# A hybrid attention and mixture-of-experts block: float32 gather for each pair of experts, earlier weight pieces, and a joined end of the last two pairs

### What does this kernel compute?

```python
def hier_moe(x, w_group, b_group, w_router, b_router, w_gate, w_up, w_down):
    ...
    # top-1 of 4 groups, top-2 of its 8 experts; tokens sorted by expert into blocks
    def expert_block(args):
        tok, w, e = args
        xb = xt[tok]
        hid = jax.nn.silu(xb @ w_gate[e]) * (xb @ w_up[e])
        return (hid @ w_down[e]) * w[:, None].astype(xb.dtype)
    ys = lax.map(expert_block, ...)
    out = jnp.zeros((n_tok, D), x.dtype).at[buf_tok].add(ys.reshape(-1, D))

def reference(...):
    ...
        x = x + jnp.einsum('bse,ed->bsd', y, w_out[l])
        x = x + hier_moe(rmsnorm(x, ffn_norm[l]), ...)
    return rmsnorm(x, final_norm)
```

### What was edited?

The gather is done for one pair (128 slots) instead of four experts (256 slots), in every pair, straight from `X2` in float32; `xs_hi` and `xs_lo` and the work that made them go. The expert outputs are added up in `ACC` instead of in `X2`. The space is used for four `ahead` buffers instead of two, and the first pair's pieces 14, 15, 12, 13, 9, 10 and 11 are issued among the loads of the second half of `w_out`. The last two pairs become one stage: gate and up of both are loaded first, then down of both. The wait for the token counts moves behind the first pair.

```diff
         X2 = proj[:, 0:T * D].rearrange("p (t c) -> p t c", t=T)
-        XS = proj[:, T * D:2 * T * D].rearrange("p (t c) -> p t c", t=T)
+        ACC = proj[:, T * D:2 * T * D].rearrange("p (t c) -> p t c", t=T)
+        ahead = [nc.alloc_sbuf_tensor_at(f"ahead{u}", [P, PIECE], F32, offset=at)[:, :]
+                 for u, at in enumerate((xt_at, xt_at + 4 * PIECE, proj_at + 4 * T * D, proj_at + 4 * (T * D + PIECE)))]

 # SyncE: the loads
+            def early_loads(k):
+                if k == 3:
+                    sp.wait_ge(o_done, len(UNITS))
+                    first_pair_piece(EP + 2)
+                    first_pair_piece(EP + 3)
+                    sp.wait_ge(xl_ready, 4)
+                    first_pair_piece(EP)
+                elif k == 4:
+                    sp.wait_ge(xl_ready, 8)
+                    first_pair_piece(EP + 1)
+                    sp.wait_ge(piece_used, OUT_PIECE + 8)
+                    first_pair_piece(9)
+                elif k == 5:
+                    first_pair_piece(10)
+                    first_pair_piece(11)
             for half in range(2):
                 for ch in range(OUT_CH):
                     for i in range(2):
                         load(OUT_PIECE + half * 8 + ch * 2 + i, ...)
+                        if half:
+                            early_loads(2 * ch + i)
+            for k in (0, 6, 1, 7, 2, 3, 8, 4, 5):
+                if k < FRONT_SLOTS:
+                    sp.wait_ge(piece_used, MOE_PIECE - FRONT_SLOTS + k + 1)
+                elif k == 4:
+                    sp.wait_ge(out_saved, 2 * OUT_CH)
+                first_pair_piece(k)

 # TensorE: the gather, and the order of a pair
-                return pe.matmul(banks[c % 4][:, 0:QUAD * SLOTS], half[:, tau, c:c + 127 * KC + 1:KC], disp[:, tau, :],
-                                 start=tau == 0 and half is XSH, stop=tau == T - 1 and half is XSL)
+                return pe.matmul(banks[c % 4][:, 0:2 * SLOTS], X2[:, tau, c:c + 127 * KC + 1:KC], disp[:, tau, :],
+                                 start=tau == 0, stop=tau == T - 1)
+            def whole_pair(pair, first=False):
+                gate_up(pair, first)
+                turn_hidden(pair)
+                down(pair, first, pair + 1)

 # TensorE: the last two pairs, a and b
+            def finish(a):
+                b = a + 1
+                gate_up(b, False, end=a)
+                ...                         # down of a, with the transposes of b's hidden part after its second step
+                down_block(a, 0)
+                scatter(a)
+                for n in range(1, 4):
+                    down_block(a, n)
+                    scatter_block(b, n - 1)
+                scatter_block(b, 3)
+            def one_round(r):
+                ...
+                a = (r + 1) * PAIRS - 2
+                gate_up(a, False)
+                turn_hidden(a)
+                ...
+                gather(a + 1, range(KC), NEXT_BANKS)

 # VectorE and ScalarE: no parts of x2; one save of 128x128 instead of 128x256 a chunk, in every pair
-            def rest_x2(ch, taus=range(T)):
-                ...
-                    dve.tensor_tensor(XSL[:, tau, c], X2[:, tau, c], XSH[:, tau, c].bitcast(F32),
-                                      ALU.subtract).then_inc(xs_lo_ready, 1)
-                    act.activation(XSH[:, tau, c], X2[:, tau, c], ACT.Copy).then_inc(xs_hi_ready, 1)
+            def whole_pair(pair, of_round, first=False):
+                before_pair(pair, of_round, first)
+                hidden(pair, pair * PAIR_PIECES + (MOE_PIECE + 16))
+                save_gather(pair + 1, NEXT_BANKS)
+                outputs(pair)
+                weigh(2 * (of_round + 1))
```

More of the change, by code:

```diff
@@ L40 @@
 PAIR_PIECES = 24
-QUAD = 4
-GROUPS = NE // QUAD
 ROUNDS = SEQ // SLOTS
@@ L198, in hybrid_block @@
         x_rest = [sem(f"x_rest{tau}") for tau in range(T)]
-        ahead_loaded = [sem(f"ahead_loaded{u}") for u in range(2)]
+        ahead_loaded = [sem(f"ahead_loaded{u}") for u in range(4)]
         slot_loaded = [sem(f"slot_loaded{n}") for n in range(EP)]
@@ L456, in hybrid_block @@
         rbias = proj[:, mo + 576:mo + 612]
[L460 to L467, removed]
+        xg = proj[:, mo:mo + KC * 2 * SLOTS].rearrange("p (c s) -> p c s", c=KC)
+        junk_out = proj[:, mo:mo + 2 * T * D // 2]
+        ahead = [nc.alloc_sbuf_tensor_at(f"ahead{u}", [P, PIECE], F32, offset=at)[:, :]
+                 for u, at in enumerate((xt_at, xt_at + 4 * PIECE, proj_at + 4 * T * D, proj_at + 4 * (T * D + PIECE)))]
+        AHEAD_PIECES = len(ahead)
         fgain = xt[:, 0:D]
@@ L560, in is_ahead @@
         def is_ahead(k, pair):
-            return isinstance(pair, int) and pair == 0 and EP <= k < EP + 2
+            return isinstance(pair, int) and pair == 0 and EP <= k < EP + AHEAD_PIECES
         def expert_piece(eng, k, pair):
@@ L569, in expert_piece @@
             before = MOE_PIECE // FRONT_SLOTS if k % EP < FRONT_SLOTS else 0
-            skipped = 1 if k % EP < 2 and not (isinstance(pair, int) and pair == 0) else 0
+            skipped = 1 if k % EP < AHEAD_PIECES and not (isinstance(pair, int) and pair == 0) else 0
             eng.wait_ge(slot_loaded[k % EP], 32 * pair + 16 * (before + k // EP + 1 - skipped))
@@ L637, in _, with pair_loads @@
                              wout_v[half, :, 4 * i:4 * i + 4, ch * NCH:(ch + 1) * NCH], NCH)
[L639 to L649, removed]
+                        if half:
+                            early_loads(2 * ch + i)
+            def pair_loads(e, pair):
+                for k in range(EP + AHEAD_PIECES if isinstance(pair, int) and pair == 0 else 0, PAIR_PIECES):
+                    if isinstance(pair, int) and pair == 1 and k < AHEAD_PIECES:
                         sp.wait_ge(piece_used, MOE_PIECE + k + 1)
@@ L653, in pair_loads @@
                     w, j = ((gate_v, up_v)[k // 2 % 2], k // 4) if k < 16 else (down_v, (k - 16) // 2)
[L654 to L658, removed]
                     sp.dma_start(expert_slot(k, pair),
                                  w[bass.ds(e + k % 2, 1), :, j * PIECE:(j + 1) * PIECE].rearrange("e p n -> (e p) n")
-                                 ).then_inc(ahead_loaded[k - EP] if is_ahead(k, pair) else slot_loaded[k % EP], 16)
+                                 ).then_inc(slot_loaded[k % EP], 16)
+            for k in (0, 6, 1, 7, 2, 3, 8, 4, 5):
[4 more added lines that the diff above has]
+                first_pair_piece(k)
             pair_loads(0, 0)
@@ L667, in _, with end_loads @@
             pair_loads(2, 1)
-            with sp.Fori(2, PAIRS - 1) as i:
+            def end_loads(e, a):
+                for at in range(2 * PAIR_PIECES):
+                    sp.wait_ge(piece_used, a * PAIR_PIECES + (MOE_PIECE - EP + at + 1))
+                    if at < 32:
+                        k = at % 16
+                        src = (gate_v, up_v)[k // 2 % 2][e + 2 * (at // 16) + k % 2, :, k // 4 * PIECE:(k // 4 + 1) * PIECE]
+                    elif at < 40:
+                        k = at - 32
+                        src = down_v[e + k % 2, :, k // 2 * PIECE:(k // 2 + 1) * PIECE]
+                    else:
+                        k = at - 40
+                        sp.dma_start(expert_slot(at, a).rearrange("p (c n) -> p c n", c=4),
+                                     down_cols_v[e + 2 + k % 2, :, :, k // 2 * NCH:(k // 2 + 1) * NCH]).then_inc(slot_loaded[at % EP], 16)
+                        continue
+                    sp.dma_start(expert_slot(at, a), src).then_inc(slot_loaded[at % EP], 16)
+            with sp.Fori(2, PAIRS - 2) as i:
                 pair_loads(2 * i, i)
-            pair_loads(NE - 2, PAIRS - 1, by_columns=True)
+            end_loads(NE - 4, PAIRS - 2)
             with sp.If(most > SLOTS):
                 for r in range(1, ROUNDS):
-                    with sp.Fori(0, PAIRS - 1) as i:
+                    with sp.Fori(0, PAIRS - 2) as i:
                         pair_loads(2 * i, i + r * PAIRS)
-                    pair_loads(NE - 2, (r + 1) * PAIRS - 1, by_columns=True)
-            last = sp.value_load(cnt_i[0:1, 1:2], min_val=PAIRS - 1, max_val=PAIRS * ROUNDS - 1)
-            sp.wait_ge(h_ready, last + 1)
+                    end_loads(NE - 4, (r + 1) * PAIRS - 2)
+            last = sp.value_load(cnt_i[0:1, 1:2], min_val=PAIRS - 2, max_val=PAIRS * ROUNDS - 2)
+            sp.wait_ge(h_ready, last + 2)
             sp.dma_start(fgain, final_norm.rearrange("(o d) -> o d", o=1).to_broadcast([P, D])).then_inc(fin_loaded, 16)
@@ L1144, in gather @@
                         for tau in range(T):
-                            for half in (XSH, XSL):
-                                last = gather_one(c, tau, half, banks)
+                            last = gather_one(c, tau, banks)
                         last.then_inc(gath_done, 1)
@@ L1156, in gather, with gather_one, gate_up @@
                         for c in chunks:
```

(178 more changed lines are left out.)

175 lines of the change are left out of this document (78 added, 97 removed).

### What did one profiled run look like?

How to read it: one execution, slowest core, us unless ns; L and a number is a source line. 1 busy time by engine, 2 the same in 40 slices (tenths; PEclk the granted TensorE clock), 3 DMA queues, 4 the chain that set the end, 5 groups by cost and what they waited for, 6 DMA issues and landing times.

```text
span 1582.2 us, 17736 instructions
## 1 busy us (share of the span) xinstructions
PE 1467.5 (93%) x6912; PEld 875.1 (55%) x6920; DVE 534.2 (34%) x800; ACT 376.7 (24%) x594; POOL 39.3 (2%) x58
## 2 busy tenths in 40 slices
PE   6999999977789997999999999999999999999996
PEld 5788888766568775435345435435435335335332
DVE  5854444366677754021121121121121121121113
ACT  5554354334343532101011011001001001001003
POOL 2000000120010000000000000000000000000000
PEclk9999999989799998999999999999999999999998
DMA  8555555502111258999999999999999999999996
GB/s 301 169 190 201 194 186 194 181 21 87 53 53 55 86 178 327 376 419 420 421 420 421 422 421 422 422 422 422 423 421 422 422 422 422 423 422 421 422 415 255
DMA packets 101562, 489.59 MB, mean 309 GB/s; under 512 B 8417, under 2 KB 12721, under 8 KB 52609
## 3 DMA queue, kind: packets, MB, share of 16 engines
q1 hardware_dynamic: 100560, 484.75, 76.8%
q0 software_dynamic: 944, 4.07, 0.8%
HBM read 486.70 MB, written 2.10 MB: 309 GB/s over the span
## 4 chain that ended last, share of the span: by engine, by line
PE 79%; DMA 10%; DVE 6%; issue 2%; ACT 2%; SPq 0%; DVEq 0%; ACTq 0%
PE bank L1184 21%; PE bank L1240 14%; DMA ring<-in_moe_w_up 10%; PE bank L1163 8%; PE bank L769 8%; PE bank L770 8%; PE bank L771 7%; PE bank L1222 2%; PE bank L992 1%; PE bank L945 1%; PE bank L1067 1%; PE bank L1259 1%; PE bank L1196 1%; DVE scr L2081 1%; ACT scr L1572 1%
## 5 line engine op out<-in xcount | busy, mean ns | idle before, releaser
L1184 PE MATMUL bank<-ring,xg 128*64 128x512 f32 x2032 | 457.9, 594 | 10.5 <-DMA ring<-in_moe_w_up 9.5
L1184 PEld LDWEIGHTS bank<-ring,xg 128*64 128x64 f32 x2032 | 152.7, 137 | 291.5 <-issue 262.3
L1240 PE MATMUL bank<-ring,scr 128*64 128x512 f32 x960 | 225.6, 622 | 15.1 <-ACT scr L1572 15.1
L769 PE MATMUL bank<-w_hi,x_hi 128*128 128x512 f32 x416 | 162.9, 392 | 5.1 <-DVE w_lo L329 5.1
L329 DVE TENSOR_TENSOR w_lo<-ring,w_hi 128x2048 fp32r<-128x2048 f32 x52 | 118.9, 2290 | 134.4 <-ACT w_hi L323 134.4
L770 PE MATMUL bank<-w_hi,x_lo 128*128 128x512 f32 x416 | 162.4, 390 | 0.0
L771 PE MATMUL bank<-w_lo,x_hi 128*128 128x512 f32 x416 | 162.3, 390 | 0.0
L1240 PEld LDWEIGHTS bank<-ring,scr 128*64 128x64 f32 x960 | 75.3, 142 | 139.2 <-issue 133.8
L2099 DVE TENSOR_TENSOR proj<-proj,bank 128x512 f32<-128x512 f32 x120 | 73.0, 679 | 178.0 <-PE bank L1222 178.0
L323 ACT ACTIVATE w_hi<-ring 128x2048 fp32r<-128x2048 f32 x52 | 99.3, 1914 | 137.6 <-PE bank L771 132.1
L2074 DVE TENSOR_SCALAR xg<-bank,gain 128x256 f32<-128x256 f32 x64 | 31.0, 484 | 233.0 <-PE bank L1163 233.0
(11 more groups left out here) (295 smaller groups left out, 1410.4 us busy)
## 6 DMA issues: line engine op xcount, KB each, us to landing
ring<-in_moe_w_up SPq DMA_DIRECT2D x128, 1024.0 KB, 18.0
ring<-in_moe_w_down SPq DMA_DIRECT2D x128, 1024.0 KB, 15.9
ring<-in_moe_w_gate SPq DMA_DIRECT2D x126, 1024.0 KB, 17.2
ring<-in_w_in SPq DMA_DIRECT2D x52, 1024.0 KB, 4.8
ring<-in_w_out SPq DMA_DIRECT2D x16, 1024.0 KB, 5.9
scr<-in_x SPq DMA_DIRECT2D x2, 1024.0 KB, 6.9
ring<-in_cmp_w_k SPq DMA_DIRECT2D x2, 1024.0 KB, 5.1
ring<-in_cmp_w_v SPq DMA_DIRECT2D x2, 1024.0 KB, 5.3
```

What stands on the lines that cost most here:

```text
L769: pe.matmul(acc, xh, w_hi, start=start, stop=False)
L1184: last = pe.matmul(bank[w][64 * u:64 * u + 64, :], xg[:, c, (2 * i + u) * SLOTS:(2 * i + u + 1) * SLOTS], expert_slot(k, pair)[:, cc * NCH ...
L1240: last = pe.matmul(bank[2 + n][64 * u:64 * u + 64, :], hT[:, c, 64 * u:64 * u + 64], expert_slot(k, pair)[:, n * NCH:(n + 1) * NCH], start ...
```

### How long did it take before?

| | before |
|---|---|
| median of three runs | 1582.5 us |
| profiled execution, time and span | 1584.32 us, 1582.2 us |
| PE busy | 1467.5 us (93%) |
| PE weight loads busy | 875.1 us (55%) |
| VectorE, ScalarE busy | 534.2 us (34%), 376.7 us (24%) |
| moved by DMA | 489.59 MB, mean 309 GB/s |
| gather L1163, two groups of 256 records | 102.7 us and 99.0 us |
| gate and up L1184, down L1240 | 457.9 us, 225.6 us |

### What was predicted before the run?

The prediction took the full weight stream as the limit, TensorE close behind; a longer gather adds eight times 7.2 us, 58 us, less some 14 us of savings, to the kernel before: 1,625 us, between 1,568 and 1,662.

### Faster or slower?

Slower: a run takes 6.0% more time than it did.

The changed kernel takes 1676.32 us (median of 4 runs, 1675.72 to 1676.73) against 1582.1 us for the kernel before (median of 4 runs): ratio 1.0599, 95% interval 1.0581 to 1.0617. The forecast was 1,625 us, with 1,662 us as its upper bound. The profiled execution took 1676.73 us, with a span of 1674.9 us. In the experiments further down the kernel before ran 13 times, with a median of 1581.9 us.

The account below looks back on a forecast made before the run.

Parts of the forecast that it names:

- what would bind: Expert stretch from about 610 us: DMA engines full at 422 GB/s, TensorE close behind with about 3.4 us slack per two pairs.
- the pace of a gather record: Gather in the expert pairs: 0.20 us assumed for each float32 record, making 25.6 us for two pairs.
- The sum: Expert pairs: gather 10.6 us longer per two pairs, 3.4 of it slack; eight times 7.2 us are 58 us.
- The two bounds of the estimate: Gather for two pairs: 19.1 us at 0.149 us a record, 30.1 us at the old 0.235 us.
- what TensorE had to spare: Gate and up loads wait 27.1 us for weights in all, about 3.4 us for each two pairs.
- the savings that did not come: Start, last pair and part of the prefetch: savings that TensorE sees were to give back some 14 us.
- the early pieces as a saving: Before the output projection is through: 7 pieces, 7.3 MB, issued while DMA is half idle, 17 us of stream.
- the way to the other side: Expert pairs: float32 loads hide, gather costs about 17 us, TensorE stays within the stream, 1,569 us; faster had chance 0.25.
- the joined end: Last pairs: gate and up of the last pair stand before the downs, saving about 4 us of waits.
- The removal of the split of x2: Path to the routing, before the experts: the split of x2 into two parts goes, saving 2 to 3 us.

### Why the forecast had the right direction and the wrong size

**The main cause.** The changed kernel takes 1676.3 us against 1582.1 us, 94 us more, mainly because the gather for two experts instead of four needs twice the loads of x2 into TensorE (1,024 instead of 512), and each of these loads reads every 16th element. Such a load lasts 310 ns and overlaps the next; one after another they kept the load path busy for 0.223 us each. With them sixteen records took 3.69 us with 128 columns behind each load, and 3.76 us with 256: a record every 0.23 us either way. Nor are the columns the limit: records of gate and up, with 512 columns behind loads of 64, came every 0.217 us. Halving the columns saved nothing, doubling the records cost 7.3 us a pair (14.8 against 7.5), and TensorE, which had waited some 27 us in all for weights, became the engine that sets the pace: 64.5 us a pair or more against 59.7 us of the weight stream. Of the 92.7 us between the two profiled executions, 83.3 lie in the 13 pairs from the first down product to that of pair 13, and 8.0 ahead of the first gather. The same kernel with contiguous loads in the gather took 1587.8 us, and with half of the gather's records left out 1589.8 us. The kernel before with a float32 gather for four experts took 1584.1 us: float32 is not the cause, the doubled number of strided loads is.

The Trainium skill, SBUF — State Buffer, section "Door 1: The DMA port swizzle", says in a note that SBUF is read in lines of 16 bytes and that an access which goes to a new line pays. The gather steps 64 bytes from element to element, and the traces agree that the step costs: 310 ns a load against 194 ns for neighbouring elements. Only these two steps were run, so the 16 bytes themselves are not shown. The Trainium skill, TensorE: Matmul & The Clock Gate, section "LDWEIGHTS (loading the stationary operand)", takes a load's time in ns as its columns over 1.2, by which 128 columns are an estimate of 107 ns. The contiguous gather comes near, with the load path busy for 118 ns a load and a record every 124 ns. The strided one does not, with 223 and 230 ns, and there the measurement decides.

**Right: what would bind.** The forecast said that the weight stream was full (422 GB/s), that TensorE had only some 3.4 us to spare for two pairs, and that a longer gather would turn this round. So it came: the stream moved 385 GB/s, and gate and up waited for no weights.

**Wrong size: the pace of a gather record.** The sum multiplied the records of two pairs, 128 instead of 64, by a time for one. It was taken as 0.20 us, between the 0.149 us of contiguous products and the 0.235 us of the old gather. It is 0.230 us. The two bounds of the estimate were not equal witnesses: the products that ran at 0.149 us load neighbouring elements (206 ns), while the old gather had the same strided load as the new one (313 ns). Nor were they the same measure: 0.149 us was busy time over count, 0.235 us the spacing in the chain. By busy time over count the contiguous gather has 0.130 us (133.0/1024), by spacing 0.124. A pair of the stretch between the first pair and pair 13 took 844.7/13 = 65.0 us; the sum had 63.3 us (59.7 and 3.6). The difference is 22 us over 13 pairs.

**Wrong size: what TensorE had to spare.** The sum took a pair of before at the stream's 59.7 us. Over these 13 pairs it took 761.4/13 = 58.6 us, because the stream was ahead of TensorE in the first pairs, so that TensorE was bound by its own work at first: from the first down product on, two pairs took 115.1 and 115.9 us (780.99 - 665.94, 896.90 - 780.99), then 119.4, and from 600 to 917 us its loads for gate and up waited 0.3 us for weights. The growth starts from that smaller time, which adds 15 us over 13 pairs. Together with the 22 us these are 37 of the 50 us by which the growth was larger than forecast (92.7 against 43 us); the rest is in the savings that did not come.

**Wrong: the early pieces as a saving.** The forecast put 17 us of stream on the early pieces and let about 14 us of savings reach the end. They cost time instead. In the queue they stand ahead of `w_out` pieces that the output projection needs: such a piece stands in the chain with 15.9 us instead of 7.1, the DMA engines are full from 560 to 580 us (412 GB/s), and the first gather starts at 626.4 us instead of 618.4. TensorE was busy for 15.1 of those 20 us instead of 19.4, and in the 20 us after them its mean granted clock was 0.78 instead of 1.00: it waited first and then worked at a lower clock. With the seven pieces behind `w_out` the first gather starts at 616.3 us and the kernel takes 1662.6 us, 13.7 us less (9.8 us less in the profiled spans). Nor does the stream keep the head start: the buffers are full before TensorE reaches the first expert, no load is issued between 615.4 and 644.7 us, and from 620 to 640 us only 93 GB/s move, against 406 before. From 560 to 660 us the kernel with the contiguous gather moved 20 us each at 412, 228, 273, 96 and 313 GB/s, 26.4 MB; the kernel before moved 191, 154, 324, 406 and 370 GB/s, 28.9 MB. The 2.5 MB are 5.8 us at 422 GB/s, an estimate of what the start costs it; its 1587.8 us are 5.9 us above the kernel before (median 1581.9 us), and the profiled spans differ by 3.8 us (1586.0 against 1582.2). So the way to the other side that the forecast named, 1,569 us with a cheap gather, does not open either: the gather took 15.8 us for two pairs there, less than the 17 us it asked for, and the time was 1587.8 us.

**Bounded, not separated: the joined end.** From the down product of pair 13 to the end the changed kernel needs 2.0 us more, though two gathers stand there (29.0 us) instead of one (15.0 us). Waits for weights went as well, so this bounds the joined end and doesn't price it; it was not run alone. With the contiguous gather, where the weight stream sets the pace as before, the same stretch took 154.1 us (1586.0 - 1431.9) against 154.8, 0.7 us less where the forecast hoped for about 4. The removal of the split of x2 is worth about 2 us on the way to the first gather, the lower end of the forecast's 2 to 3: that gather starts at 618.4 us in the kernel before, at 616.5 us in the kernel before with the float32 gather for four experts, and at 616.3 us in the changed kernel with the early pieces behind `w_out`.

### What carries over to other kernels?

Count the stationary loads as well as the columns: where a load is strided, as here by 64 bytes, it can set the pace of a record by itself, and a split into half as wide products then doubles the time. Read the pace from the spacing of records in the chain for the very access pattern in question; another pattern's pace is no bound. And a load issued early into a queue takes its place from what stands behind it: here it gained nothing, as the queue had urgent loads behind it and the buffers did not let the stream go on afterwards.

### What was not expected of the hardware?

- The stride alone is worth a factor of 1.86 on float32 products of 128 columns: sixteen records took 3.69 us at 64 bytes from element to element, and 1.98 us for neighbours.
- Contiguous float32 products of this shape came every 0.124 us in the gather. The 0.149 us that the forecast read from the first half of the kernel is busy time over count; where sixteen of those products stand together in the chain (318.67 us), they took 1.80 us, 0.113 us each.
- A float32 gather of 256 columns, two records for a product, costs about what two products of the split type cost: 0.24 against 0.235 us a record, behind loads of 306 and 313 ns. No run with contiguous loads tells the load and the 256 columns apart there; but the loads of the float32 one were busy for 0.228 us each (116.7 us for 512), and float32 records of 512 columns behind smaller loads came every 0.217 us, which points to the load.
